# Reordering the squares, the raw parts and the norm's sums around five delayed RMS norms

### Which function is being tuned?

```python
def rmsnorm(x, w):
    x32 = x.astype(jnp.float32)
    r = lax.rsqrt(jnp.mean(x32 * x32, axis=-1, keepdims=True) + EPS)
    return (x32 * r).astype(x.dtype) * w

def modulate(h, shift, scale):
    return h * (1 + scale) + shift

def swiglu(h, w_i, w_o):
    g, u = jnp.split(h @ w_i, 2, axis=-1)
    return (jax.nn.silu(g) * u) @ w_o

# trunk_layer, for the latent stream xl and in the same way for the context xc
xl = xl + 0.5 * g1l * swiglu(modulate(rmsnorm(xl, norm_w[0]), sh1l, sc1l), w_ffn1_in, w_ffn1_out)
hl = modulate(rmsnorm(xl, norm_w[1]), sh2l, sc2l)
# mix = token_mixer(hl, hc, ...): input projection, attention and convolution, output projection
xl = xl + g2l * mix_l
xl = xl + 0.5 * g3l * swiglu(modulate(rmsnorm(xl, norm_w[2]), sh3l, sc3l), w_ffn2_in, w_ffn2_out)
```

### What does the change do?

On TensorE the partition sum of the squares moves ahead of the eight low-weight products of the first half unit, and the spread of the reciprocal moves from the middle of the second half unit to the end of the first. On ScalarE the square of the last two chunks comes before their raw high part, the root's table is loaded before a weight conversion, and another conversion goes behind the move of the factor. On VectorE that conversion goes into the modulation loop, the raw low part of chunk 6 goes ahead of the update of chunk 7, and the two last additions of squares are dropped; GpSimd does them.

```diff
--- before.py
+++ after.py
@@ -556,19 +556,6 @@
                                 last.then_inc(half_begun, 1)
                             if sub == kc == 0 and m == 1:
                                 last.then_inc(unit_begun, 1)
-                        if unit == 0 and sub == 1 and kc == 3:
-                            pe.wait_ge(sem("rinv_ready"), k + 1)
-                            for tc in range((T - t0) // P):
-                                last = nc.tensor.matmul(bank[SUM_BANK][:, tc * P:(tc + 1) * P], norm_rinv[:, tc:tc + 1].broadcast_to([P, P]),
-                                                        ident, start=True, stop=True, skip_group_check=True)
-                            last.then_inc(sem("rinv_spread"), 1)
-                            At.delayed = k + 1
-                    pe.wait_ge(half_ready, At.half + 1)
-                    for kc in range(KC):
-                        last = nc.tensor.matmul(accs[sub], w_lo[:, buffer, kc, :], hi(kc), start=False, stop=kc == KC - 1)
-                    if sub == 1 or marks[0] is not None:
-                        last.then_inc(marks[sub], 1)
-                    At.half += 1
                     if unit == sub == 0:
                         pe.wait_ge(sem("side_done"), At.turned)
                         pe.wait_ge(sem("square_added"), adds_before(name) + adds(name))
@@ -577,6 +564,19 @@
                                                     ones[:, 0:1], start=tc == 0, stop=True, skip_group_check=True)
                         last.then_inc(sem("norm_summed"), 1)
                         At.norms = n + 1
+                    pe.wait_ge(half_ready, At.half + 1)
+                    for kc in range(KC):
+                        last = nc.tensor.matmul(accs[sub], w_lo[:, buffer, kc, :], hi(kc), start=False, stop=kc == KC - 1)
+                    if sub == 1 or marks[0] is not None:
+                        last.then_inc(marks[sub], 1)
+                    At.half += 1
+                    if unit == sub == 0:
+                        pe.wait_ge(sem("rinv_ready"), k + 1)
+                        for tc in range((T - t0) // P):
+                            last = nc.tensor.matmul(bank[SUM_BANK][:, tc * P:(tc + 1) * P], norm_rinv[:, tc:tc + 1].broadcast_to([P, P]),
+                                                    ident, start=True, stop=True, skip_group_check=True)
+                        last.then_inc(sem("rinv_spread"), 1)
+                        At.delayed = k + 1
                     if unit == 1 and sub == 0:
                         pe.wait_ge(sem("bias_row"), k + 1)
                         for q in range(2):
@@ -1047,16 +1047,16 @@
 
                 n, t0, k = NORM_AT[name], START[name], DELAYED.index(name)
                 for kc in range(ADDED, KC):
+                    square(name, kc)
                     raw_high(name, kc)
-                    square(name, kc)
+                nc.scalar.activation(small[:, 72:73], const("eps"), ACT.Sqrt)
                 convert(first, 1)
-                nc.scalar.activation(small[:, 72:73], const("eps"), ACT.Sqrt)
                 act.wait_ge(sem("norm_summed"), n + 1)
                 nc.scalar.activation(norm_rms[:, 0:(T - t0) // P], bank[SUM_BANK][:, 0:(T - t0) // P], ACT.Sqrt, bias=const("eps"),
                                      scale=1.0 / D).then_inc(sem("rms_ready"), 1)
-                convert(second, 0)
                 act.wait_ge(sem("rinv_spread"), n + 1)
                 nc.scalar.activation(norm_scale[:, t0:], bank[SUM_BANK][:, 0:T - t0], ACT.Copy).then_inc(sem("scale_moved"), 1)
+                convert(second, 0)
                 for kc in range(KC + 1):
                     modulate(name, kc)
                     if kc == 4:
@@ -1502,13 +1502,6 @@
                     nc.vector.scalar_tensor_tensor(lo, x[:, kc, a:b], scales[:, kc, which:which + 1], hi.bitcast(F32), ALU.mult, ALU.subtract)\
                         .then_inc(sem("raw_ready"), 1)
 
-            def add_square(name, kc):
-
-                n, t0 = NORM_AT[name], START[name]
-                dve.wait_ge(sem("square_ready"), KC * n + kc + 1)
-                dve.wait_ge(sem("square_added"), adds_before(name) + kc - 1)
-                nc.vector.tensor_tensor(square_sum[:, t0:], square_sum[:, t0:], squares[:, kc % 4, t0:], ALU.add).then_inc(sem("square_added"), 1)
-
             def delayed_norm(name, first, second, third):
 
 
@@ -1536,6 +1528,8 @@
                         dve.wait_ge(sem("h_high"), before + c + 1)
                         nc.vector.tensor_tensor(lo(c)[:, t0:], scaled[:, c % N_SCALED, t0:], hi(c)[:, t0:].bitcast(F32), ALU.subtract)\
                             .then_inc(sem("h_ready"), 1)
+                    if kc == 1:
+                        convert(second, 0)
                     if kc == 5:
                         convert(second, 1)
                 convert(third, 0)
@@ -1680,11 +1674,11 @@
                     older = n - 2
                     if delayed and older >= 0 and older // 2 % len(GROUPS) == len(GROUPS) - 1:
                         raw_low(norm_after, 2 * (older // 2 // len(GROUPS)) + older % 2)
+                if delayed:
+                    raw_low(norm_after, KC - 2)
                 update_chunk(update, KC - 1, t0)
                 if delayed:
-                    for kc in (KC - 2, KC - 1):
-                        raw_low(norm_after, kc)
-                        add_square(norm_after, kc)
+                    raw_low(norm_after, KC - 1)
 
             def out_product(name, update, t0, norm_after):
                 delayed = norm_after in DELAYED
@@ -1699,11 +1693,11 @@
                         update_chunk(update, n - 1, t0)
                     if n >= 2 and delayed:
                         raw_low(norm_after, n - 2)
+                if delayed:
+                    raw_low(norm_after, 6)
                 update_chunk(update, 7, t0)
                 if delayed:
-                    for kc in (KC - 2, KC - 1):
-                        raw_low(norm_after, kc)
-                        add_square(norm_after, kc)
+                    raw_low(norm_after, 7)
 
             def mla_and_conv(i):
                 tag, t0 = f"mix{i}", CTX if i == DEPTH - 1 else 0
@@ -2130,7 +2124,7 @@
 
                 n, t0 = NORM_AT[name], START[name]
                 pool.wait_ge(sem("norm_summed"), n) if n else None
-                for kc in range(1, ADDED):
+                for kc in range(1, adds(name) + 1):
                     pool.wait_ge(sem("square_ready"), KC * n + kc + 1)
                     if kc > 1:
                         pool.wait_ge(sem("square_added"), adds_before(name) + kc - 1)
```

### What did one profiled run look like?

How to read it: one execution, slowest core, us unless ns; L and a number is a source line. 1 busy time by engine, 2 the same in 40 slices (tenths; PEclk the granted TensorE clock), 3 DMA queues, 4 the chain that set the end, 5 groups by cost and what they waited for, 6 DMA issues and landing times.

```text
span 2470.0 us, 32013 instructions
## 1 busy us (share of the span) xinstructions
PE 2337.5 (95%) x12918; PEld 1884.2 (76%) x12918; DVE 1205.7 (49%) x2075; ACT 864.6 (35%) x1391; POOL 163.9 (7%) x114
## 2 busy tenths in 40 slices
PE   5999999999999999999999999999988996889998
PEld 3777777875777777777777788689987885658888
DVE  2323333547662222344223336775554767457984
ACT  3222222424452222233222225354444553332233
POOL 1000000014000000000000000310010004000001
PEclk8999999999999999999999999999998996879999
DMA  6444454320134444534444423235542230013433
GB/s 264 170 172 174 175 196 171 119 85 18 52 137 170 171 170 171 205 136 171 170 173 175 164 102 120 86 115 176 188 171 89 108 112 17 1 52 137 154 137 137
DMA packets 48313, 340.16 MB, mean 138 GB/s; under 512 B 5168, under 2 KB 7216, under 8 KB 7344
## 3 DMA queue, kind: packets, MB, share of 16 engines
q1 hardware_dynamic: 47136, 337.15, 36.4%
q10 hardware_dynamic: 1040, 1.05, 0.1%
HBM read 337.13 MB, written 1.05 MB: 137 GB/s over the span
## 4 chain that ended last, share of the span: by engine, by line
PE 88%; DVE 7%; ACT 3%; DMA 1%; issue 1%; POOL 1%; SPq 0%; DVEq 0%; ACTq 0%; POOLq 0%
PE bank L500 43%; PE bank L508 21%; PE bank L969 6%; PE bank L472 4%; PE bank L554 2%; PE bank L810 1%; DMA raw<-stream 1%; PE bank L789 1%; PE bank L568 1%; DVE h L1923 1%; DVE w_lo L1458 1%; PE bank L769 1%; ACT w_hi L1017 1%; PE bank L529 1%; PE bank L798 1%
## 5 line engine op out<-in xcount | busy, mean ns | idle before, releaser
L1458 DVE TENSOR_TENSOR w_lo<-raw,w_hi 128x1024 fp32r<-128x1024 f32 (+1 forms) x389 | 469.0, 1206 | 947.1 <-ACT w_hi L1017 946.5
L1017 ACT ACTIVATE w_hi<-raw 128x1024 fp32r<-128x1024 f32 (+1 forms) x389 | 404.5, 1040 | 1111.0 <-PE bank L500 1093.6
L500 PE MATMUL bank<-hidden_hi,w_hi 128*128 128x512 f32 (+1 forms) x1408 | 507.2, 369 | 2.5 <-ACT w_hi L1017 2.5
L500 PE MATMUL bank<-hidden_lo,w_hi 128*128 128x512 f32 (+1 forms) x1408 | 500.2, 364 | 0.0
L500 PE MATMUL bank<-h_hi,w_hi 128*128 128x512 f32 (+1 forms) x1416 | 465.6, 346 | 6.9 <-ACT w_hi L1017 5.4
L500 PE MATMUL bank<-h_lo,w_hi 128*128 128x512 f32 (+1 forms) x1416 | 460.3, 342 | 0.0
L500 PEld LDWEIGHTS bank<-hidden_hi,w_hi 128*128 128x128 f32 x1408 | 266.4, 189 | 69.2 <-issue 28.0
L508 PE MATMUL bank<-hidden_hi,w_lo 128*128 128x512 f32 (+1 forms) x1408 | 312.5, 363 | 3.4 <-DVE w_lo L1458 3.4
L500 PEld LDWEIGHTS bank<-h_hi,w_hi 128*128 128x128 f32 x1416 | 270.0, 191 | 48.7 <-issue 12.9
L500 PEld LDWEIGHTS bank<-hidden_lo,w_hi 128*128 128x128 f32 x1408 | 266.6, 189 | 40.7
L500 PEld LDWEIGHTS bank<-h_lo,w_hi 128*128 128x128 f32 x1416 | 270.0, 191 | 30.1 <-issue 0.5
(11 more groups left out here) (274 smaller groups left out, 2176.0 us busy)
## 6 DMA issues: line engine op xcount, KB each, us to landing
raw<-stream SPq DMA_DIRECT2D x317, 1024.0 KB, 4.9
x<-x_in SPq DMA_DIRECT2D x1, 2048.0 KB, 10.6
consts<-consts_in SPq DMA_DIRECT2D x1, 1136.5 KB, 6.1
x<-ctx_in ACTq DMA_DIRECT2D x1, 1024.0 KB, 5.7
out<-x SPq DMA_DIRECT2D x2, 512.0 KB, 3.0
params<-params_in SPq DMA_DIRECT2D x1, 413.5 KB, 3.5
```

What stands on the lines that cost most here:

```text
L500: last = nc.tensor.matmul(acc, w_hi[:, buffer, kc, :], v(first_chunk + kc), start=start and kc == n == 0, stop=False)
L1017: nc.scalar.activation(w_hi[:, buffer, 0:chunks, :], raw[at % RING][:, 0:chunks, sub * P:(sub + 1) * P], ACT.Copy)\
L1458: nc.vector.tensor_tensor(w_lo[:, buffer, 0:chunks, :], raw[at % RING][:, 0:chunks, sub * P:(sub + 1) * P], w_hi[:, buffer, 0:chunks, :].b ...
```

### How fast was the old version?

| quantity | value |
|---|---|
| median of 3 runs (lowest to highest) | 2468.33 us (2466.83 to 2471.77) |
| the profiled execution: time, span | 2471.77 us, 2470.0 us |
| busy: PE, PEld, DVE, ACT, POOL | 95%, 76%, 49%, 35%, 7% of the span |
| PE busy | 2337.5 us |
| chain that ended last: PE, DVE, ACT | 88%, 7%, 3% |
| mean granted clock of TensorE | 0.965 of full speed |
| w_hi by ScalarE (L1017), w_lo by VectorE (L1458), mean of one | 1040 ns, 1206 ns |
| addition of a square on GpSimd (L2138) | 1391 ns mean |

### What was expected?

TensorE was taken to bound the kernel (2337.5 of 2470.0 us busy). Losses at the five norms summed to 7.3 us; later waits might absorb one, so about 6 us more: 2474 us, range 2469 to 2478.

### What happened to the run time?

Slower: a run takes 0.62% more time than it did.

The changed kernel takes 2484.91 us (median of 5 runs, 2479.28 to 2485.93) against 2468.33 us: 16.6 us lost. The ratio, taken over the runs and not between the two medians, is 1.0062 with a 95% interval of 1.0048 to 1.0077. The time lies above the forecast range (2469 to 2478 us) by 7 us. The profiled execution of the changed kernel has a span of 2487.3 us, 17.3 us more than the one of before.

What follows compares the result with a forecast made beforehand.

Steps and rivals of the forecast that it cites:

- the order on VectorE: VectorE does raw low part 6 before updating chunk 7; at the first norm that update was to start 1.35 us later.
- TensorE's late start on chunk 7: At the first norm, TensorE was to get chunk 7 about 1.2 us later, after about 0.15 us came back.
- the granted clock: TensorE's clock at the five norms: the prediction had no term for it and called TensorE's work the same.
- the length of a raw low part: VectorE, first norm: chunk 6's high part was to end about 452.25 us, the low part's second half about 452.7.
- The order on ScalarE: ScalarE squares chunk 6 (0.62 us) before making the high part (0.91 us) that VectorE needs, so that ends about 452.25 us.
- The reciprocal of the root: Waits behind table load and two conversions: about 0.3 us more behind down projections; holds TensorE 1.8 us at the half-width norm.
- The total forecast for that norm: Second norm behind an output projection, half-width products: raw part 0.7 us, and the reciprocal holding TensorE 1.8 us.
- the three norms behind a down projection: TensorE was to lose 1.5 us at each, 4.5 us in all, from late chunk 7 and the reciprocal.
- the first behind an output projection: First norm behind an output projection: more slack there, so a loss of only about 0.3 us.
- The strongest other side: VectorE's update of chunk 7 not held up, high part being early: about 2467 us; no separate chance given.

### Why the prediction missed the size

The prediction said slower, at 2474 us with 2478 us as the upper end; the kernel takes 2484.9 us, 16.6 us more than before instead of about 6. The direction and the order on VectorE behind it were right. Two steps of the sum were not: TensorE's late start on chunk 7, put at 1.2 us, was 2.5 us at the first norm, and the granted clock, put at nothing, added about 9.7 us at the five norms in the profiled execution.

**The main cause, as forecast in kind:** two steps on VectorE bring the last raw operands late. VectorE makes the raw low part of each chunk of `x` (the remainder beside ScalarE's raw high part), which TensorE multiplies. It works in order, so the low part of chunk 6, put ahead of the update of chunk 7, holds up that update, and TensorE then waits for the last low part. With only this part put back behind the update, the kernel took 2471.7 us (ratio 1.0024 instead of 1.0062), and the gap between TensorE's products at the first norm fell from 2.41 to 0.78 us. With the last two additions of squares put back on VectorE as well it took 2471.0 us (1.0014), 4.1 us above the kernel before on that chip: the two steps together carry about three quarters of the loss.

**The first mis-sized term: the length of a raw low part.** The prediction put the update 1.35 us later and TensorE's start on chunk 7 about 1.2 us later, with the low part at its old 0.87 us. Measured at the first norm: the update came 1.99 us later and TensorE's start on chunk 7 2.48 us later, twice the forecast. The prediction moved the additions to GpSimd and counted only their own 1.39 us. But beside such an addition a half of a low part (128x256) took 1.22 us, and 0.47 us without, so that the two low parts took 1.61 and 1.58 us. With the additions back on VectorE they took 0.88 us again, and the kernel 2473.7 us. The update of `x`, which reads one operand from PSUM, took 0.87 us beside an addition and without. The Trainium skill, page "GPSIMD Engine Reference", section "Key points", says that GpSimd shares its SBUF interfaces with VectorE and that instructions with two SBUF inputs contend; by that rule the low part, which reads `x` and its high part from SBUF, is the one to suffer, and the traces agree (1.22 against 0.47 us).

The trace of before already held this. By the source view of the low part's line, its fastest, median and slowest instruction were (ns):

```profile
L1502 DVE SCALAR_TENSOR_TENSOR hidden_lo<-x,scales,hidden_hi x56: 470/480/1283, 360.0 to 1647.5; 128x256 fp32r<-128x256 f32 x56
```

The slowest, 1283 ns, was 2.7 times the median; of the line's 72 instances (the 16 not shown write another tile) 19 took over 0.6 us, and all 19 ran beside one of GpSimd's additions of squares. Each of these 19, and each of the 29 in the changed kernel, ended 0.28 to 0.29 us after that addition did, so for these halves the addition's end set when they were done.

**The order on ScalarE made both worse.** The prediction saw that the square ahead of the high part delays the low part by its 0.62 us; it missed that this also starts GpSimd's addition just when the low part runs. With only the high part put back ahead of the square, GpSimd's additions and VectorE's order left as changed, the low parts took 0.88 and 0.89 us, and the kernel 2475.5 us (1.0029). So the three steps do not add up: putting back any one of them recovered about half of the 16.6 us or more (what stayed over the kernel before was 5.8, 7.7 and 8.6 us).

**The term that was left out: the clock.** The prediction counted waits, 7.3 us at the five norms and about 6 of them in the time, and nothing for the clock. The five stretches of the program from a norm's first product on raw operands to the shift product that follows took 55.4 us in the profiled execution before and 75.8 us after. Of these 20.4 us about 10.6 are idle time of TensorE, the term that was forecast, and about 9.7 are longer products, nearly all at a granted clock of 0.50. At the first norm the clock fell after a gap of 2.41 us and the eight one-column products of the sum, and the low products behind it took 3.76 instead of 2.02 us. With products that nothing reads in place of the wait the clock was 1.00 there, and the five stretches took 68.6 instead of 75.8 us. With TensorE's old order, where eight full products follow the wait, the clock held as well at the first three norms. What lies right ahead does not decide it alone: with the two additions back on VectorE the same wait of 0.98 us and the same small products were followed by half clock at the first norm and not at the third. The Trainium skill, page "TensorE: Matmul & The Clock Gate", section "What's actually happening", says that the clock is set by how busy the engine has been recently and has the two levels; the trace agrees in the levels (0.50 and 1.00 of full speed). In the time of the whole the clock's part is not shown: with the wait filled the ratio was 1.0062 as with the change (the medians lay 13.4 and 16.6 us above the kernel before), and with TensorE's order put back it was 1.0081. Half clock also falls elsewhere, and the part of the program behind the fifth norm took 808.7 to 818.3 us from one profiled execution to the next.

**The reciprocal and the sum of the terms.** The reciprocal of the root now has only the low products of one half unit to hide behind. The prediction gave it 0.3 us at each norm behind a down projection and 1.8 us at the last norm, which has 256 tokens instead of 512. At the first norm TensorE did not wait for it at all, since the low products had become so slow. At the last norm it came when forecast, but held TensorE 1.21 us, since TensorE was later too: it had waited 1.09 us for the raw low part, against 0.7 us forecast. The wait for the reciprocal stayed, at 1.22 us, with both steps on VectorE put back. The total forecast for that norm (2.5 us) came near what was measured (2.8 us). For the three norms behind a down projection 1.5 us each were forecast and 5.6, 4.0 and 5.3 us measured, for the first behind an output projection 0.3 us against 2.7 us. The last of the three down projections also has raw products of 256 columns, which cover less: TensorE waited 0.33 and 0.89 us for raw low parts there before the change, and 0.68 and 2.96 us after. The prediction took it for one of full width.

**What stays open.** With both steps on VectorE put back, 4.1 us over the kernel before remain. In the profiled execution 2.0 us of them lie at the last norm behind a down projection, where the waits were as before and the clock fell behind the sum's small products, and 1.7 us at the last norm, at the reciprocal. Both point to TensorE's new order: with that order alone put back, TensorE did not wait for the reciprocal at the last norm, and its stretch took 8.6 instead of 9.6 us. But no run put it back together with the steps on VectorE, and none put back the moves of the table load and the weight conversions.

**The strongest other side** was that the high part comes early enough for the update not to be held up. It did not happen: the update started 1.99 us later.

### What carries over to other kernels?

When work moves from VectorE to GpSimd, ask which VectorE instructions will run beside it: those with two SBUF inputs took 2.6 times as long here (1.22 against 0.47 us), and the slowest instance of their line in the trace of before (1283 ns against a median of 480 ns) said so in advance. In an engine that works in order, put nothing that waits for a third engine ahead of the instruction that starts the critical chain. And a TensorE wait of 1 to 3 us that is followed by small products can cost more than its length: at the first norm here a gap of 2.4 us came to 5.6 us.

### What was not expected of the hardware?

A wait of 1.08 us at the second of the five norms (`norm30`), with the sum's small products behind it, was followed by half clock as the one of 2.41 us at the first was: the low products took 3.65 us instead of 1.99 us, and the granted clock was 0.61 in the 4 us in question.

```profile
702.35 0.50 PE L554 MATMUL bank<-hidden_hi,w_hi 128*128 128x512 f32 x1 [1.08 <-DVE hidden_lo L1502]
...
702.92 0.96 PE L563 MATMUL bank<-consts,rinv 128*128 128x1 f32 x8
703.75 3.65 PE L569 MATMUL bank<-hidden_hi,w_lo 128*128 128x512 f32 x8
```

The windows view of the same kernel there:

```profile
704.00:708.00 4.00, 4.00 (x15) 3.29 (x16) 0.87 (x2) 0.19 (x1) 0.00 (x0) 0.61 0.00 0
```

The reverse was seen too: with TensorE's old order put back, 2.41 us of waiting at the first norm, with eight full products behind it, left the clock at 1.00. And at the last norm of the changed kernel a wait of 1.09 us with four one-column products behind it left it at 1.00 as well, so the length of the wait alone does not tell.
